# A group's product moved into the next group's x job, and VectorE's group work spread over both jobs

## What was changed

The 24 matmuls of a group's product (`ssd`) leave the end of the z job. They stand behind the fifth chunk of the next group's x job, and for the last group behind the fifth chunk of the first `gate_b` job. The transposes of x stand two chunks later in the z job. On VectorE, `Xdt` and the skip product go to the start of the next x job (`scale_x`); the product of `E` with `cbm` is made in two halves, one late in the z job and one early in the next x job (`weigh`); the gate comes at the sixth chunk there, the variance at its end, and the scaling and turning (`finish_scale`) between the evacuation (`conv_in`) and the taps (`conv_taps`) of the conv. ScalarE's squares and root follow to where their inputs are, and its copy of the turned x goes to the end of the z job.

```diff
--- before.py
+++ after.py
@@ -857,20 +857,33 @@
             feature_chunks("B1", uh, ul, range(6, CD), CD - 1)
             feature_job("C1")
 
+            def ssd(i=None):
+
+                pe.wait_ge(w_ready, lin(GROUPS, i, 1) if i is None else i)
+                pe.wait_ge(xdt_ready, lin(GROUPS, i, 1) if i is None else i)
+                pe.wait_ge(t_moved[1], use(1, ("Y", GROUPS - 1)) - 1 if i is None else lin(use(1, ("Y", 0)) - 2, i, 1))
+                for h in range(HPG):
+                    c = slice(h * HEAD_DIM, (h + 1) * HEAD_DIM)
+                    nc.tensor.matmul(A[:, 1, 0, c], E[:, h, 0:P], Xdt[:, 0, c], start=True, stop=True)
+                    nc.tensor.matmul(A[:, 1, 1, c], E[:, h, P:2 * P], Xdt[:, 0, c], start=True, stop=False)
+                    mm = nc.tensor.matmul(A[:, 1, 1, c], E[:, h, 2 * P:3 * P], Xdt[:, 1, c], start=False, stop=True)
+                mm.then_inc(t_ready[1], 1)
+
             def group(i=None):
                 chunk[0] = first(("x", 0))
                 per = 2 * CD
                 claim(("x", 0), i)
+                feature_chunks(("x", 0), uh, ul, range(0, 5), CD - 1, i, per)
                 if i is None:
-                    feature_chunks(("x", 0), uh, ul, range(0, 5), CD - 1, i, per)
                     cb(1, 0)
                     feature_chunks(("x", 0), uh, ul, range(5, 6), CD - 1, i, per)
                     cb(1, 1)
                 else:
-                    feature_chunks(("x", 0), uh, ul, range(0, 6), CD - 1, i, per)
+                    ssd(i)
+                    feature_chunks(("x", 0), uh, ul, range(5, 6), CD - 1, i, per)
                 feature_chunks(("x", 0), uh, ul, range(6, CD), CD - 1, i, per)
                 claim(("z", 0), i)
-                token_chunks(("z", 0), uh, ul, range(0, 5), CD - 1, i, per)
+                token_chunks(("z", 0), uh, ul, range(0, 7), CD - 1, i, per)
 
                 pe.wait_ge(xc_silu, lin(1, i, 1))
                 claim_area(0, ("xT", 0), i, 1)
@@ -878,17 +891,7 @@
                     for m in range(M):
                         tr = nc.tensor.transpose(A[:, 0, t, m * P:(m + 1) * P], xc[:, m, t * P:(t + 1) * P], ident[:])
                 tr.then_inc(t_ready[0], 1)
-                token_chunks(("z", 0), uh, ul, range(5, CD), CD - 1, i, per)
-
-                pe.wait_ge(w_ready, lin(1, i, 1))
-                pe.wait_ge(xdt_ready, lin(1, i, 1))
-                claim_area(1, ("Y", 0), i)
-                for h in range(HPG):
-                    c = slice(h * HEAD_DIM, (h + 1) * HEAD_DIM)
-                    nc.tensor.matmul(A[:, 1, 0, c], E[:, h, 0:P], Xdt[:, 0, c], start=True, stop=True)
-                    nc.tensor.matmul(A[:, 1, 1, c], E[:, h, P:2 * P], Xdt[:, 0, c], start=True, stop=False)
-                    mm = nc.tensor.matmul(A[:, 1, 1, c], E[:, h, 2 * P:3 * P], Xdt[:, 1, c], start=False, stop=True)
-                mm.then_inc(t_ready[1], 1)
+                token_chunks(("z", 0), uh, ul, range(7, CD), CD - 1, i, per)
 
             group()
             with pe.Fori(1, GROUPS) as g:
@@ -896,7 +899,10 @@
             chunk[0] = first(("gate_b", 0))
             for j in range(NJ):
                 claim(("gate_b", j))
-                token_chunks(("gate_b", j), uh, ul, range(CD), CD - 1)
+                token_chunks(("gate_b", j), uh, ul, range(5), CD - 1)
+                if j == 0:
+                    ssd()
+                token_chunks(("gate_b", j), uh, ul, range(5, CD), CD - 1)
             pe.wait_ge(yn_low, GROUPS)
 
             def turn_merged(j):
@@ -1221,27 +1227,25 @@
                 per = 2 * CD
                 if i is not None:
                     finish_z(0, i - 1)
-                to(c0 + 2, i, per)
-                if i is not None:
+                if i is None:
+                    to(c0 + 4)
+                    conv_silu("C1", cT[:], bc_silu)
+                else:
+                    to(c0 + 7, i, per)
                     finish_square(0, i - 1)
-                to(c0 + 3, i, per)
+                to(c0 + CD, i, per)
                 if i is not None:
                     root(g_root + 1, i - 1)
-                else:
-                    to(c0 + 4)
-                    conv_silu("C1", cT[:], bc_silu)
-                to(c0 + CD, i, per)
                 act.wait_ge(seg_ready, lin(1, i, 1))
                 nc.scalar.activation(E[:], E[:], ACT.Exp).then_inc(exp_ready, 1)
-                to(c0 + CD + 4, i, per)
+                to(c0 + CD + 6, i, per)
                 conv_silu(("x", 0), xc[:], xc_silu, i)
-                to(c0 + CD + 6, i, per)
+                to(c0 + 2 * CD, i, per)
 
                 act.wait_ge(t_ready[0], lin(use(0, ("xT", 0)), i, 1))
                 if i is not None:
                     act.wait_ge(gated, i)
                 nc.scalar.activation(X[:], A[:, 0], ACT.Copy).then_inc(t_moved[0], 1)
-                to(c0 + 2 * CD, i, per)
 
             group()
             with act.Fori(1, GROUPS) as g:
@@ -1249,15 +1253,15 @@
             c0 = first(("gate_b", 0))
             at_chunk[0] = c0
             finish_z(GROUPS - 1)
-            to(c0 + 2)
+            to(c0 + 7)
             finish_square(GROUPS - 1)
-            to(c0 + 3)
+            to(c0 + CD)
             roots[0] = g_root + GROUPS
             root(roots[0])
 
             def yn_split(b):
 
-                act.wait_ge(y_loaded, 256 * GROUPS)
+                act.wait_ge(y_loaded, 256 * (b + 1))
                 for k in range(b * M, (b + 1) * M):
                     a = nc.scalar.activation(ynh[:, k], yn[:, k], ACT.Copy, scale=cols[:, NG_COL + k:NG_COL + k + 1])
                 a.then_inc(yn_high, 1)
@@ -1789,8 +1793,23 @@
             g_root = roots[0]
 
             GROUP_STEPS = 5
-            FIRST_STEPS = 2
+            FIRST_STEPS = 1
             step0 = steps[0]
+
+            def weigh(hs, g0, i=None):
+
+                dve.wait_ge(exp_ready, lin(g0 + 1, i, 1))
+                c = cbm[:, g0:g0 + 1] if i is None else cbm[:, bass.ds(i + g0, 1)]
+                return nc.vector.tensor_tensor(E[:, hs], E[:, hs], c.to_broadcast([P, HPG // 2, 3 * P]), ALU.mult)
+
+            def scale_x(g0, i=None):
+
+                dve.wait_ge(t_moved[0], lin(use(0, ("xT", g0)), i, 1))
+                dt_sl = slice(g0 * HPG, (g0 + 1) * HPG) if i is None else bass.ds(i * HPG + g0 * HPG, HPG)
+                nc.vector.tensor_tensor(heads(Xdt[:]), heads(X[:]), small[:, DTV:DTV + T, dt_sl].unsqueeze(3).to_broadcast([P, T, HPG, HEAD_DIM]),
+                                        ALU.mult).then_inc(xdt_ready, 1)
+                link(nc.vector.tensor_tensor(heads(yb[:]), heads(X[:]),
+                                             d_bc[:, dt_sl].unsqueeze(1).unsqueeze(3).to_broadcast([P, T, HPG, HEAD_DIM]), ALU.mult))
 
             def group(i=None):
                 c0 = first(("x", 0))
@@ -1805,11 +1824,11 @@
                     conv("C1", cT, INNER // P + GROUPS + M)
                 else:
                     to(c0 + 1, i, per)
+                    scale_x(0, i - 1)
+                    to(c0 + 2, i, per)
+                    weigh(slice(HPG // 2, HPG), 0, i - 1).then_inc(w_ready, 1)
+                    to(c0 + 6, i, per)
                     finish_gate(0, i - 1)
-                    to(c0 + 3, i, per)
-                    finish_var(0, i - 1)
-                    to(c0 + 4, i, per)
-                    finish_scale(0, i - 1)
                 if i is None:
                     to(c0 + 5)
                     cb_masked(1, 0)
@@ -1831,18 +1850,14 @@
                         to(c0 + 7)
                 l.then_inc(seg_ready, 1)
                 to(c0 + CD, i, per)
-                conv(("x", 0), xc, 0, i, per, M)
-                to(c0 + CD + 4, i, per)
-                dve.wait_ge(exp_ready, lin(1, i, 1))
-                c = cbm[:, 0:1] if i is None else cbm[:, bass.ds(i, 1)]
-                nc.vector.tensor_tensor(E[:], E[:], c.to_broadcast([P, HPG, 3 * P]), ALU.mult).then_inc(w_ready, 1)
+                if i is not None:
+                    finish_var(0, i - 1)
+                conv_in(("x", 0), i, per)
+                if i is not None:
+                    finish_scale(0, i - 1)
+                conv_taps(("x", 0), xc, 0, i, per, M)
                 to(c0 + CD + 6, i, per)
-                dve.wait_ge(t_moved[0], lin(use(0, ("xT", 0)), i, 1))
-                dt_sl = slice(0, HPG) if i is None else bass.ds(i * HPG, HPG)
-                nc.vector.tensor_tensor(heads(Xdt[:]), heads(X[:]), small[:, DTV:DTV + T, dt_sl].unsqueeze(3).to_broadcast([P, T, HPG, HEAD_DIM]),
-                                        ALU.mult).then_inc(xdt_ready, 1)
-                link(nc.vector.tensor_tensor(heads(yb[:]), heads(X[:]),
-                                             d_bc[:, dt_sl].unsqueeze(1).unsqueeze(3).to_broadcast([P, T, HPG, HEAD_DIM]), ALU.mult))
+                weigh(slice(0, HPG // 2), 0, i)
                 to(c0 + 2 * CD, i, per)
 
             group()
```

(10 more changed lines are left out.)

## The program it belongs to

```python
def ssd_scan(xh, dt, A, Bm, Cm):
    ...
    X = (xh * dt[..., None]).reshape(b, c, CHUNK, g, r, p)
    a = (dt * A).reshape(b, c, CHUNK, g, r)
    a_cs = jnp.cumsum(a, axis=2)
    ...
    seg = a_cs[:, :, :, None] - a_cs[:, :, None, :]
    Lmat = jnp.exp(jnp.where(mask, seg, -jnp.inf))
    CB = jnp.einsum('bclgn,bcsgn->bclsg', Cc, Bc)
    y_diag = jnp.einsum('bclsg,bclsgr,bcsgrp->bclgrp', CB, Lmat, X)
    ...

def ssd_mixer(z, xbc, dt_raw, conv_w, conv_b, dt_bias, a_log, d_skip, norm_g):
    xbc = jax.nn.silu(causal_depthwise_conv(xbc, conv_w, conv_b))
    ...
    y = ssd_scan(xs, dt, A, Bm, Cm) + d_skip.astype(jnp.float32)[:, None] * xs.astype(jnp.float32)
    y = y.reshape(b, s, SSD_INNER).astype(z.dtype) * jax.nn.silu(z)
    y = rms_norm(y.reshape(b, s, SSD_GROUPS, SSD_INNER // SSD_GROUPS), ...)
    return y.reshape(b, s, SSD_INNER)
```

## The kernel as it stood

| what | value |
| --- | --- |
| time, median of 3 | 2750.21 us |
| profiled execution: time, span | 2751.63 us, 2750.0 us |
| TensorE, VectorE, ScalarE busy, share of the span | 99%, 59%, 47% |
| one pass of the loop (1453 to 1505 us): TensorE, VectorE, ScalarE busy | 51.61, 41.35, 27.69 of 52.00 us |
| in it, the group's product, lines 888 to 890 (TensorE) | 3.0, 3.4 and 3.4 us by records that overlap |
| granted TensorE clock in it | 1.00 |

### Profiler output for the unedited kernel

How to read it: one execution, slowest core, us unless ns; L and a number is a source line. 1 busy time by engine, 2 the same in 40 slices (tenths; PEclk the granted TensorE clock), 3 DMA queues, 4 the chain that set the end, 5 groups by cost and what they waited for, 6 DMA issues and landing times.

```text
span 2750.0 us, 39291 instructions
## 1 busy us (share of the span) xinstructions
PE 2719.7 (99%) x13990; PEld 2331.4 (85%) x13990; DVE 1633.9 (59%) x1912; ACT 1288.3 (47%) x1442; POOL 346.4 (13%) x619
## 2 busy tenths in 40 slices
PE   8999999999999999999999999999999999999998
PEld 7888888888899889989989888888978888888887
DVE  5555555444577556787887765566565555554444
ACT  5444444444454544455555564445654444444443
POOL 1121212000000000011311201223002122120000
PEclk9999999999999999999999999999999999999999
DMA  7777767666566665566666666677457676676554
GB/s 223 210 206 201 211 199 210 196 198 198 164 183 192 206 200 181 171 195 189 190 198 184 191 204 200 202 232 228 164 162 209 201 205 206 205 210 199 196 197 160
DMA packets 286209, 541.46 MB, mean 197 GB/s; under 512 B 27456, under 2 KB 27840, under 8 KB 285856
## 3 DMA queue, kind: packets, MB, share of 16 engines
q1 hardware_dynamic: 263104, 504.07, 59.7%
q0 software_dynamic: 22976, 36.07, 4.8%
q10 hardware_dynamic: 32, 0.01, 0.0%
HBM read 519.53 MB, written 2.16 MB: 190 GB/s over the span
## 4 chain that ended last, share of the span: by engine, by line
PE 94%; DVE 4%; ACT 1%; issue 1%; DMA 1%; DVEq 0%; SPq 0%; ACTq 0%
PE J L634 25%; PE J L636 25%; PE J L635 25%; PE J L668 5%; PE J L671 5%; PE J L670 5%; DVE wl L1385 1%; PE A L890 1%; PE A L889 1%; PE A L888 1%; ACT wh L991 0%; DVE E L1828 0%; DMA raw<-in_w_mix_out_dram 0%; DVE E L1829 0%; PE A L685 0%
## 5 line engine op out<-in xcount | busy, mean ns | idle before, releaser
L1385 DVE TENSOR_TENSOR wl<-raw,wh 128x1024 fp32r<-128x1024 f32 x950 | 1155.3, 1223 | 977.7 <-ACT wh L991 971.1
L991 ACT ACTIVATE wh<-raw 128x1024 fp32r<-128x1024 f32 x950 | 1004.0, 1060 | 1269.4 <-PE J L636 1017.0
L634 PE MATMUL J<-wh,ul 128*128 128x512 f32 x2048 | 801.9, 392 | 7.7 <-DVE wl L1385 4.9
L635 PE MATMUL J<-wh,uh 128*128 128x512 f32 x2048 | 798.9, 390 | 0.0
L636 PE MATMUL J<-wl,uh 128*128 128x512 f32 x2048 | 798.8, 390 | 0.0
L634 PEld LDWEIGHTS J<-wh,ul 128*128 128x128 f32 x2048 | 385.7, 188 | 94.1 <-issue 12.7
L636 PEld LDWEIGHTS J<-wl,uh 128*128 128x128 f32 x2048 | 385.6, 188 | 80.7
L635 PEld LDWEIGHTS J<-wh,uh 128*128 128x128 f32 x2048 | 385.8, 188 | 79.0
L668 PE MATMUL J<-ul,wh 128*128 128x256 f32 x1088 | 310.5, 285 | 2.0 <-DVE ul L1486 2.0
L671 PE MATMUL J<-uh,wl 128*128 128x256 f32 x1088 | 308.8, 284 | 0.0
L670 PE MATMUL J<-uh,wh 128*128 128x256 f32 x1088 | 308.8, 284 | 0.0
(11 more groups left out here) (273 smaller groups left out, 2173.6 us busy)
## 6 DMA issues: line engine op xcount, KB each, us to landing
raw<-in_ffn_w_dram SPq DMA_DIRECT2D x528, 512.0 KB, 4.4
raw<-in_w_in_dram SPq DMA_DIRECT2D x257, 512.0 KB, 3.8
raw<-in_w_ssd_out_dram SPq DMA_DIRECT2D x64, 512.0 KB, 3.6
raw<-in_w_pool_out_dram SPq DMA_DIRECT2D x32, 512.0 KB, 4.1
raw<-in_w_mix_out_dram SPq DMA_DIRECT2D x32, 512.0 KB, 6.0
hraw<-turned POOLq DMA_DIRECT2D x320, 32.0 KB, 4.0
csb<-cs_dram POOLq DMA_DIRECT2D x16, 512.0 KB, 6.3
raw<-in_pool_w_dram SPq DMA_DIRECT2D x8, 512.0 KB, 5.0
```

Source lines behind the costliest of these rows:

```text
L634: nc.tensor.matmul(o[:, t], b, wh[:, r, kk], start=(k == 0 and kk == 0), stop=False)
L635: nc.tensor.matmul(o[:, t], a, wh[:, r, kk], start=False, stop=False)
L991: nc.scalar.activation(wh[:, r], raw[:, r], ACT.Copy).then_inc(high, 1)
L1385: nc.vector.tensor_tensor(wl[:, r], raw[:, r], wh[:, r].bitcast(F32), ALU.subtract).then_inc(low, 1)
```

## On the chip

Run time went up by 0.63%.

The changed kernel took 2769.26 us (median of 4 runs, 2767.3 to 2770.6), the kernel before beside it 2751.41 us: ratio 1.0063, 95% interval 1.0051 to 1.0076. It is slower by 17.8 us. The page of the kernel after: the span, the busy times by engine, and the group of the matmuls that open a token chunk, with the idle time ahead of them behind the second bar.

A forecast was written before the change was run, and what follows sets the result against it. VectorE's gapless work ahead of each pass's fourth z chunk was taken to bound the group jobs; 2.34 us of scaling and turning plus 0.2 variance less 0.1 latency, 7 x 2.45 = 17 us, gave 2767 us, range 2760 to 2773.

The forecast's parts named there:

- The place of the bottleneck: Group jobs: TensorE starves only at each pass's fourth z chunk, waiting for a low part of the weights, 4.3 us in 7 cases.
- the gapless stretch: VectorE from the split at 1471.77 to that at 1483.60: decay pieces, a split, x evacuation, two sets of conv taps.
- The product's move: Group's product into the x job: operands ready early, but nothing waited for them before; matmuls cost TensorE the same time there.
- The size of a wait: Fourth z chunk, each of the 7 looped passes: waits some 2.45 us more, 17 us in all.
- a hidden latency: VectorE, after the x evacuation: 0.1 us of the moved operations' time hides the latency there.

## Afterwards

### Why the prediction was right, and where its sum was off

**The main cause.** The change puts the reciprocal, the scaling and the turning of the previous group's result, 2.35 us of VectorE's time, between the evacuation of x and the taps of its conv. There VectorE already worked without a gap, and a split, which forms the low part of the weights of the fourth z chunk, stands behind it in program order. So TensorE waits 2.6 us for that split in each of the seven looped passes, where it waited 0.6 us on average. With this move made alone in the kernel before, the time was 2769.88 us, the same as with the whole change (2769.26 us). With it taken out of the changed kernel and put behind the taps, the time was 2753.56 us. The Trainium skill, on the page "PSUM — Partial Sum Buffer", section "Engine vs sequencer instructions", calls VectorE's queue strict FIFO. The trace agrees: the split's high part was ready near 1496.7, and VectorE began the split at 1498.39, when the taps ahead of it were through.

**The place of the bottleneck: right.** The prediction said that TensorE starves at one place only, the fourth z chunk of each pass, that the gapless stretch of VectorE ahead of it decides, and that the gate, done earlier in the x job, doesn't delay the start of that stretch. After the change the waits were still 7, at the same chunk, and the time from the start of the stretch to TensorE's last matmul ahead of the wait was 12.43 us in each of the seven passes of both kernels (in one of them 1471.77 to 1484.20, and 1484.33 to 1496.76).

**The product's move: right that it is worth nothing.** The product's operands are ready early in its new place, but nothing had waited for them before. With the product in the x job and the weighting in halves, but the scaling and turning behind the taps and the exponential ahead of the root, the kernel took 2750.9 us against 2751.53: no difference.

**The size of a wait: too large.** The sum was 2.34 us for the scaling and turning, 0.2 for the variance, less 0.1 for a hidden latency: about 2.45 us a pass, 17 us in all. In the pass that was read, the wait grew by 2.23 us. The scaling and turning took 2.35 us, the variance lengthened the stretch by only 0.07 us (1491.32 to the next start at 1491.39), and the operations hid 0.16 us of the latency behind the evacuation: before, 1.49 us passed from its start to that of the taps (1478.75 to 1480.24), and after, 1.33 us to that of the reciprocal (1491.39 to 1492.72).

Over all seven passes the wait grew by only 14.1 us, 2.0 a pass, because before the change it was not the same in all of them: it ran from 1.00 us in the first looped pass to 0.35 in the last. What differed between the passes was the length of the first set of taps of the conv. VectorE's timeline of the kernel before shows the set in the first, the sixth (the one that was read) and the seventh looped pass:

```profile
1218.92 2.02 DVE L1641 TENSOR_SCALAR xc<-x_in,cols 128x256 f32<-128x256 f32 x4 [0.28 <-DVE x_in L1627]
...
1480.24 1.41 DVE L1641 TENSOR_SCALAR xc<-x_in,cols 128x256 f32<-128x256 f32 x4 [0.27 <-DVE x_in L1627]
...
1532.21 1.38 DVE L1641 TENSOR_SCALAR xc<-x_in,cols 128x256 f32<-128x256 f32 x4 [0.27 <-DVE x_in L1627]
```

After the change the set takes 1.37 or 1.38 us in all seven passes. So some 1.8 us of the old waits went away, which the sum, read from a pass with a short set, could not contain.

**A term that was missing.** The time grew by 17.8 us and the waits by 14.1. Most of the rest is the clock: in three of the seven passes TensorE's granted clock fell to half behind the wait, and these passes were longer by 1.1 us. The evacuations of x in the kernel after show one such pass and the one behind it:

```profile
1381.79 1.23 DVE L1631 TENSOR_TENSOR x_in<-J,rbc 128x1024 f32<-128x1024 f32 x1
...
1437.16 1.22 DVE L1631 TENSOR_TENSOR x_in<-J,rbc 128x1024 f32<-128x1024 f32 x1
...
1491.39 1.22 DVE L1631 TENSOR_TENSOR x_in<-J,rbc 128x1024 f32<-128x1024 f32 x1
```

The first took 55.37 us from one evacuation to the next and its neighbour 54.23. Three times 1.14 us make 3.4 us, and 14.1 + 3.4 = 17.5. The two errors of the sum, some 3 us each, nearly cancelled, so it was luck that the forecast of 2767 us came out better than its terms.

**The second suspect: real, but hidden.** ScalarE's exponential now waits behind the root of a late variance, so the high part of that chunk's weights is late as well. It cost 0.4 us a pass when the scaling and turning were taken out of VectorE's stretch (2753.56 us), and nothing once the exponential also went ahead of the root (2750.9 us). In the changed kernel it costs nothing, since VectorE is later still. With the reciprocal and the scaling left in the stretch and only the turning behind the taps, the kernel took 2756.26 us and the wait was 1.27 us a pass: the later of the two, not their sum. The prediction did not look at this path.

### What to carry to other kernels

Where engines run in program order, an operation's price is set by the next thing behind it that another engine needs: the same 2.35 us cost nothing where VectorE was waiting anyway, and 2 us a pass between a full stretch and a split that TensorE was already waiting for. Before work is moved, look for the stretch of an engine without idle time that ends in somebody's wait, and keep out of it whatever isn't needed by its end. When a late chain is shortened, the next one shows at once: look at what else of the same move came later.

### What the runs showed of the hardware

TensorE's granted clock fell behind some of the longer waits, which the prediction did not foresee. The next two lines are stretches of the kernel after, right behind the wait of two different passes, each with a wait of 2.61 us. The columns are the stretch, its length, busy time and count of instructions of PE, PEld, DVE, ACT and POOL, the granted clock, the DMA share and GB/s:

```profile
1390.15:1392.85 2.70, 2.68 (x6) 2.17 (x7) 2.58 (x5) 0.00 (x0) 2.70 (x6) 0.50 0.61 124
```

```profile
1445.50:1448.20 2.70, 2.66 (x12) 2.17 (x12) 2.58 (x5) 0.00 (x0) 2.70 (x6) 1.00 0.63 147
```

At 0.50 TensorE began 6 matmuls in 2.70 us, at 1.00 it began 12. TensorE's timeline of the kernel after in the first of these passes shows the step in and the step out:

```profile
1390.17 0.77 PE L634 MATMUL J<-wh,ul 128*128 128x512 f32 x1 [2.61 <-DVE wl L1389]
...
1391.16 0.63 PE L636 MATMUL J<-wl,uh 128*128 128x512 f32 x1
1391.59 0.63 PE L634 MATMUL J<-wh,ul 128*128 128x512 f32 x1
...
1393.49 0.40 PE L636 MATMUL J<-wl,uh 128*128 128x512 f32 x1
1393.72 0.39 PE L634 MATMUL J<-wh,ul 128*128 128x512 f32 x1
```

The distance between two starts is 0.43 us at first and 0.23 us from 1393.49 on, with the granted clock first at its lower level, 1.2 GHz, and then at its upper, 2.4 GHz. The Trainium skill, page "TensorE: Matmul & The Clock Gate", section "Part 1: The HAM clock gate (the "warmup" mystery)", names these two levels and says that "the default state is throttled, and activity releases the throttle". The trace agrees in the levels, and in the loop each fall stood right behind idle time of TensorE. In the changed kernel it came in the first, fourth and seventh looped pass. With the scaling and turning moved alone it came in the second, fourth and sixth, and the passes between two evacuations of x were again of two kinds, 54.1 and 55.3 us. Where the waits were 0.35 to 1.3 us (the kernel before and the three kernels without the whole of the scaling and turning in that stretch) the granted clock was 1.00 in every pass of the loop. Why equal waits of 2.61 us brought a fall in some passes and none in others stays open; no run here tried it.

The first set of taps, four operations of one shape, took 1.41 to 2.02 us in six looped passes of the kernel before, and 1.37 to 1.39 us wherever else it was read. In those six passes, and in no looped pass of another kernel, GpSimd was issuing the loads of `csb` while the set ran. This is the issue in the first of them:

```profile
1219.05 1.78 POOL L571 DMA_DIRECT2D csb<-cs_dram  x2 [4.03 <-DMA yn<-y_turn]
```

Moving the turning moved these loads too, since GpSimd issues them behind the moves of the turned result. GpSimd's issues for the turned result alone left the set at 1.37 us: in the kernel after they ran from 1222.14 on, the set from 1221.77. That the slow sets and the loads of `csb` overlap is shown; that the one slows the other is not, since no run changed it alone.
